# Need-ordered first iterations, a two-pair part first, and the row scale moved onto the gate in the last part of each FFN

## The edit

FFN parts are 2, 3, 3 and 3 pairs. The first iteration makes all four sums of block 6 first, in a tile of its own, and mixes blocks 4 and 7 later; in FFN 0 and 1 TensorE takes the first half of u1 and of u2 before the statistics, and VectorE the variance ahead of the mixes. The copy of the last hidden pair on ScalarE goes ahead of the weight unit of product 4. In the last part the row scale is put on the activated gate (`t2`), so that the down output is added to `h` in one operation. PSUM slots go round in the order 3, 1, 2, 0, and the count starts anew behind each FFN and at three more places. Shortened diff:

```diff
-PAIRS = (3, 3, 3, 2)
+PAIRS = (2, 3, 3, 3)
...
+TURN = (3, 1, 2, 0)
...
+            def ahead(n):
+
+                return TURN[(count[0] + n) % SLOTS]
+
             def group(name, reader=None, s=None):
 
                 if s is None:
-                    s = count[0] % SLOTS
+                    s = ahead(0)
                     count[0] += 1
                 free(s)
                 owner[s] = reader or ("dve", "rd:" + name)
...
@@ -697,14 +703,21 @@
                 bH, bL = blocks[f]
                 st = f"gu{f}0"
                 slots = {"g": (3, 1), "u": (2, 0)}
-                for i, p in enumerate(PLAIN):
-                    what, e = p[0], int(p[1]) - 1
+                runs = [("g1", None), ("g2", None)]
+                if f < 2:
+                    runs += [("u1", 0), ("u2", 0), ("u1", 1), ("u2", 1)]
+                else:
+                    runs += [("u1", None), ("u2", None)]
+                for p, only in runs:
+                    i, what, e = PLAIN.index(p), p[0], int(p[1]) - 1
                     b = XI[(1, 2)[e]]
-                    weights(U0[st] + i)
+                    if only == 1:
+                        if p == "u1":
+                            ffn_stats(f, 0)
+                    else:
+                        weights(U0[st] + i)
                     for j, k in ([(j, k) for k in range(KP) for j in range(2)] if p == "g1" else
-                                 [(j, k) for j in range(2) for k in range(KP)]):
-                        if p == "u1" and (j, k) == (1, 0) and f < 2:
-                            ffn_stats(f, 0)
+                                 [(j, k) for j in range(2) for k in range(KP) if only in (None, j)]):
                         if e == 0 and k == 0:
                             group(f"{st}:0:{what}{j}", ("dve", f"rd:{st}:0:{what}{j}"), slots[what][j])
                         if what == "g" and j == 0:
@@ -797,6 +810,7 @@
                                     done(ins, f"{st}:{4 * dg + d}")
                             if js[-1] < n - 1:
                                 done(ins, f"{st}:u{dg * n + js[-1]}")
+                count[0] = 0
...
@@ -1244,27 +1261,38 @@
                         on_dve(f"{st}:0:g{j}")
                         fn(nc.scalar.activation(t2[:, j, 0:T], t1[:, j, 0:T], ACT.Silu), f"{st}:0:silu{j}")
 
-                block6(f, 0)
-                block6(f, 1)
-                high(u + RING, f"{st}:0:g1.1")
-                if f > 2:
-                    root(f"f{f}", T)
-                block47(f, 0)
-                block6(f, 2)
-                block47(f, 1)
-                block6(f, 3)
-                high(u + 1 + RING, f"{st}:0:g2.1")
-                if f >= 2:
-                    silu()
-                block47(f, 2)
-                block47(f, 3)
                 if f < 2:
                     root(f"f{f}", T)
+                    high(u + RING, f"{st}:0:g1.1")
+                    on_pe(f"{st}:0:u1.1")
+                    for k in range(KP):
+                        block5(f, k, gain)
+                    for k in range(KP):
+                        block6(f, k)
                     silu()
-                high(u + 2 + RING, f"{st}:0:u1.1")
-                for k in range(KP):
-                    block5(f, k, gain)
-                high(u + 3 + RING, f"{st}:0:u2.1")
+                    high(u + 1 + RING, f"{st}:0:g2.1")
+                    high(u + 2 + RING, f"{st}:0:u1.1")
+                    block47(f, 0)
+                    block47(f, 1)
+                    high(u + 3 + RING, f"{st}:0:u2.1")
+                    block47(f, 2)
+                    block47(f, 3)
+                else:
+                    for k in range(KP):
+                        block6(f, k)
+                    high(u + RING, f"{st}:0:g1.1")
+                    if f > 2:
+                        root(f"f{f}", T)
+                    high(u + 1 + RING, f"{st}:0:g2.1")
+                    silu()
+                    block47(f, 0)
+                    block47(f, 1)
+                    high(u + 2 + RING, f"{st}:0:u1.1")
+                    for k in range(KP):
+                        block5(f, k, gain)
+                    high(u + 3 + RING, f"{st}:0:u2.1")
+                    block47(f, 2)
+                    block47(f, 3)
                 return f"{st}:0"
 
             def gating(f, part, it, before):
@@ -1299,12 +1327,14 @@
                         silu(1)
                     elif p == 4:
                         silu(0)
+                    if p == 4 and it == PAIRS[part] - 1:
+                        hidden_high(f, f"{st}:{it}")
                     high(u + i + RING, f"{st}:{it}:{p}.1")
                     if p == 1 and before:
                         hidden_high(f, before)
-                if f == 2 and part == 0 and it == 1:
-                    on_dve("var:kv")
-                    fn(nc.scalar.activation(sd[:, :], var[:, :], ACT.Abs_reciprocal_sqrt), "sd:kv")
+                    if f == 2 and (part, it, p) == (1, 0, 3):
+                        on_dve("var:kv")
+                        fn(nc.scalar.activation(sd[:, :], var[:, :], ACT.Abs_reciprocal_sqrt), "sd:kv")
                 return f"{st}:{it}"
 
             def hidden_high(f, name):
@@ -1324,7 +1354,6 @@
                             before = first_gating(f, own_gain)
                         else:
                             before = gating(f, part, it, before)
-                    hidden_high(f, before)
                     st = f"dn{f}{part}"
                     for dg in range(2):
                         steps = down_steps(n, dg, part)
@@ -1346,10 +1375,10 @@
                         act.wait_ge(s_x[k // 2], 16)
                     plain_block(0, k, ("ffn1_norm",))
             high(2)
-            for k in range(KP):
-                square(0, k)
+            square(0, 0)
+            square(0, 1)
             high(3)
-            for k in range(KP, KD):
+            for k in range(2, KD):
                 square(0, k)
             high(4)
             for k in range(KP):
@@ -1667,17 +1696,16 @@
 
             def sum6(f, k, gain):
 
+                on_act(f"u:f{f}:{k}")
+                do(V.scalar_tensor_tensor(sixes[f][:, k, :], d5s[f][:, k, :], gcol(*gain, k), u12s[f][:, k, :],
+                                          ALU.mult, ALU.add), f"t6:f{f}:{k}")
+
+            def sum47(f, k, gain):
+
                 t = mixes[f][k % 2]
-                on_act(f"u:f{f}:{k}")
                 if k >= 2:
                     on_act(f"x47h:f{f}:{k - 2}")
-                do(V.scalar_tensor_tensor(t[:, 2, :], d5s[f][:, k, :], gcol(*gain, k), u12s[f][:, k, :],
-                                          ALU.mult, ALU.add), f"t6:f{f}:{k}")
-
-            def sum47(f, k, gain):
-
-                t = mixes[f][k % 2]
-                do(V.scalar_tensor_tensor(t[:, 0, :], rows(f, KP + k)[:, 0, :], gcol(*gain, KP + k), t[:, 2, :],
+                do(V.scalar_tensor_tensor(t[:, 0, :], rows(f, KP + k)[:, 0, :], gcol(*gain, KP + k), sixes[f][:, k, :],
                                           ALU.mult, ALU.subtract))
                 do(V.scalar_tensor_tensor(t[:, 1, :], rows(f, k)[:, 1, :], gcol(*gain, k), u12s[f][:, k, :],
                                           ALU.mult, ALU.subtract), f"t7:f{f}:{k}")
...
+
                 own()
-                sum47(f, k, gain)
-                block6(f, k)
+                for k in ks:
+                    sum47(f, k, gain)
+                for k in ks:
+                    block47(f, k)
 
...
@@ -1745,12 +1774,16 @@
                 do(V.tensor_tensor(like(out, T), slot(name, T), like(rs[:, 0:T], T), ALU.mult),
                    "rd:" + name, *names)
 
+            folded = {f"gu{f}{len(PAIRS) - 1}:{it}:s0" for f in range(5) for it in range(PAIRS[-1])}
+
             def up_first(f, name):
 
                 T = ftok(f)
                 TH = T // 2
                 on_pe(name + ":4.1")
                 on_act(name + ":silu0")
+                if name + ":s0" in folded:
+                    own(name + ":s0")
                 do(V.tensor_tensor(m[:, :, 0:TH], halves(C.slot.get(name + ":x", 0), T), t2[:, :, 0:TH], ALU.mult),
                    "rd:" + name + ":x", name + ":m")
 
@@ -1774,38 +1807,54 @@
                         do(V.tensor_tensor(pairs(t1[:, j, 0:T]), halves(C.slot.get(f"{name}:g{j}", 0), T), r, ALU.mult),
                            f"rd:{name}:g{j}", f"{name}:g{j}")
 
+                def ups():
+                    for j in range(2):
+                        on_pe(f"{name}:u2.{j}")
+                        on_act(f"{name}:silu{j}")
+                        do(V.scalar_tensor_tensor(pairs(m[:, j, 0:T]), halves(C.slot.get(f"{name}:u{j}", 0), T), -1.0,
+                                                  pairs(t2[:, j, 0:T]), ALU.mult, ALU.mult),
+                           f"rd:{name}:u{j}", *([f"{name}:m"] if j else []))
+
                 own()
-                mix(f, 0, gain)
-                mix(f, 1, gain)
```

(128 more changed lines are left out.)

## The computation

```python
h = h + 0.5 * swiglu(rmsnorm(h, ffn1_norm[l]), w_gate, w_up, w_down)   # FFN 0 and 2
h = h + pool_mixer(u, ...)            # l = 0;  mla_attention(u, ...) for l = 1
h = h + 0.5 * swiglu(rmsnorm(h, ffn2_norm[l]), w_gate, w_up, w_down)   # FFN 1 and 3
...
hf = rms_norm(x, ffn_norm_g[l]) @ w_ffn_in[l]                          # FFN 4
gt, up = jnp.split(hf, 2, axis=-1)
x = x + (jax.nn.silu(gt) * up) @ w_ffn_out[l]
```

## Baseline

| engine | busy us | share of the span |
|---|---|---|
| TensorE matmul | 2462.3 | 95% |
| TensorE weight load | 2234.8 | 87% |
| VectorE | 1525.8 | 59% |
| ScalarE | 1474.3 | 57% |
| GpSimd | 419.1 | 16% |

### Its profile

The page is one execution under the profiler, slowest core; times in us unless marked ns, Lnnn a source line. Parts: engine busy times, 40 slices in busy tenths (PEclk is TensorE's granted clock), DMA queues, the critical chain, the costliest instruction groups (busy, mean ns, idle before and its releaser), DMA issues.

```text
span 2580.2 us, 40125 instructions
## 1 busy us (share of the span) xinstructions
PE 2462.3 (95%) x16270; PEld 2234.8 (87%) x16270; DVE 1525.8 (59%) x2070; ACT 1474.3 (57%) x1911; POOL 419.1 (16%) x437
## 2 busy tenths in 40 slices
PE   6999988999999899999999999899989999999999
PEld 6999988999999898997678999866767888899898
DVE  6565556565566765566565655563896323556555
ACT  6474456644756645657556546554755645566454
POOL 0111110101111111111001111111565111011111
PEclk8999999999999999999999999999999999999999
DMA  5776783666868577877227678765444788586776
GB/s 170 182 186 172 182 209 78 154 172 162 205 170 200 134 183 188 210 176 189 65 58 195 158 187 212 187 153 128 116 103 116 178 193 191 122 212 160 192 188 156
DMA packets 250793, 425.35 MB, mean 165 GB/s; under 512 B 13025, under 2 KB 171361, under 8 KB 250609
## 3 DMA queue, kind: packets, MB, share of 16 engines
q0 software_dynamic: 53568, 195.06, 40.7%
q1 hardware_dynamic: 197040, 227.72, 27.3%
HBM read 225.60 MB, written 2.10 MB: 88 GB/s over the span
## 4 chain that ended last, share of the span: by engine, by line
PE 76%; DVE 14%; ACT 5%; issue 3%; DMA 2%; SPq 0%; DVEq 0%; ACTq 0%
PE ps L653 36%; PE ps L770 34%; DVE conv L2148 4%; DVE m L1887 1%; DVE wS L1617 1%; PE ps L1033 1%; PE ps L717 1%; ACT wL L1163 1%; ACT wH L1164 1%; DMA raw<-in_w_dq 1%; PE ps L947 1%; PE ps L934 1%; DVE h L1892 1%; PE ps L824 1%; ACT wH L1159 1%
## 5 line engine op out<-in xcount | busy, mean ns | idle before, releaser
L770 PE MATMUL ps<-xbH,wH 128*128 128x256 f32 (+1 forms) x2800 | 791.2, 283 | 23.4 <-DVE xbL L1665 11.5
L770 PE MATMUL ps<-xbH,wL 128*128 128x256 f32 (+1 forms) x2800 | 788.6, 282 | 0.0
L770 PE MATMUL ps<-xbL,wH 128*128 128x256 f32 (+1 forms) x2800 | 788.3, 282 | 0.0
L593 POOL DMA_DIRECT2D wL<-raw x372 | 321.6, 864 | 2127.8 <-ACT wL L1163 2098.4
L1163 ACT ACTIVATE wL<-raw 128x1024 fp32r<-128x1024 f32 x372 | 393.6, 1058 | 352.0 <-PE ps L653 190.4
L770 PEld LDWEIGHTS ps<-xbH,wH 128*128 128x128 f32 x2800 | 528.1, 189 | 28.3 <-DVE xbL L1665 12.0
L770 PEld LDWEIGHTS ps<-xbH,wL 128*128 128x128 f32 x2800 | 528.5, 189 | 0.0
L770 PEld LDWEIGHTS ps<-xbL,wH 128*128 128x128 f32 x2800 | 527.6, 188 | 0.4
L1159 ACT ACTIVATE wH<-wS 128x1024 fp32r<-128x1024 f32 x200 | 212.7, 1064 | 511.8 <-DVE wS L1617 502.7
L1164 ACT ACTIVATE wH<-raw 128x1024 fp32r<-128x1024 f32 x375 | 393.1, 1048 | 2.7 <-DMA raw<-in_ffn_w_gate 2.5
L653 PE MATMUL ps<-aH,wH 128*128 128x264 f32 (+1 forms) x1232 | 350.7, 331 | 13.2 <-DVE aL L1762 13.2
(11 more groups left out here) (291 smaller groups left out, 3296.3 us busy)
## 6 DMA issues: line engine op xcount, KB each, us to landing
wL<-raw POOLq DMA_DIRECT2D x372, 512.0 KB, 5.8
raw<-in_ffn_w_gate SPq DMA_DIRECT2D x88, 512.0 KB, 6.7
raw<-in_ffn_w_up SPq DMA_DIRECT2D x88, 512.0 KB, 6.5
raw<-in_ffn_w_down SPq DMA_DIRECT2D x88, 512.0 KB, 5.3
raw<-in_w_in SPq DMA_DIRECT2D x56, 512.0 KB, 3.9
raw<-in_w_ffn_in SPq DMA_DIRECT2D x44, 512.0 KB, 5.2
raw<-in_w_ffn_out SPq DMA_DIRECT2D x22, 512.0 KB, 4.8
raw<-in_w_o SPq DMA_DIRECT2D x12, 512.0 KB, 5.3
```

The lines of the kernel that those rows point to most:

```text
L593: nc.gpsimd.dma_start(wL[:, u % RING, :], raw[:, UNITS[u].raw % RAW, :], accum_op=ALU.add).then_inc(lo_in[u % RING], 16)
L770: ins = nc.tensor.matmul(ps[:, 2 * s + j, 0:TH], lhs, rhs, start=p in (1, 5, 2) and k == q == 0, stop=p in (2, 3, 4) and k == KP - 1 and q ...
```

## Forecast, written ahead of the run

TensorE, busy 2462.3 of 2580.2 us, was taken as the bound, so only its 118 us standing still and lowered clock could yield: 17 + 10 + 11 + 6 + 3 = 47 us, from 2586.5 to about 2540 us, between 2527 and 2557.

## On the chip

The edit saved 1.5% of the run time.

The changed kernel takes 2546.05 us (median of four runs, 2544.93 to 2554.20) against 2586.38 us: a ratio of 0.985, 95% interval 0.983 to 0.988, so 38 us by the ratio. Run once more on another chip, it gave 0.987 (0.984 to 0.990). The profiled execution is the longest of its four, 2554.20 us, so its trace accounts for 28.1 us of span (2580.2 to 2552.1); 27 us of them are idle time of TensorE, 117.9 us before and 90.9 after.

What follows compares the result with a forecast made beforehand.

Steps and rivals of the forecast that it cites:

- The last hidden pair's copy goes first: 11 us: FFN ends, two last parts: ScalarE's hidden copy ahead of a late weight load removes 11 of TensorE's 13.2 us wait.
- The next stage waits 17.0 us for the last down outputs; the fused output saves 5 us, and 1 at the end: FFN ends: dropping one of two 0.7 us operations and its hand-over per output saves 5 us, 1 at kernel's end.
- 25 us of waits for the variance fall by 23; put-off work costs 3 us in each of the two FFNs: net 17: First iterations, first two FFNs: 23 of 24.9 us variance waits go; late blocks 4, 7 cost 3 us each; net 17.
- In the other three FFNs 10 us of waits for block 5 go: First iterations of the other three FFNs: 11.5 us of block 5 waits go, 1.5 come back: 10 us gained.
- Fewer stops give back 3 us of clock: Stretches with stops, granted clock 0.89 to 0.96: fewer TensorE stops raise it, giving back 3 us.
- The way to the other side: After every first iteration VectorE lags, TensorE waits 10 us more than charged in each of five FFNs: 2590 us; slower 0.03.
- a beginning rated at 27 us: First iterations of all FFNs: claimed gain of 17 us in the first two and 10 in the other three.
- an end rated at 17 us and some clock: FFN ends: claimed 11 us from the hidden copy, 6 from the fused output, plus part of the 3 us clock.

## Afterwards

### Why the forecast time came out near, and its steps did not

The main cause of the 38 us is at the ends of the FFNs, where the forecast had put the smaller part. In the traces, from the first of the last down products to the next FFN, the five ends together are 35.1 to 36.5 us shorter for the same work. The beginnings, from an FFN's first matmul to the end of its first down products, are between 3.2 us shorter and 3.4 us longer, and the steady stretches between 5.0 to 6.2 us longer. The largest single piece at the ends is the place of one ScalarE copy, the high part of the last hidden pair: put back behind a weight unit, it made the kernel 15 us slower. The rest is shared by the PSUM slot order and the fused down output. The beginnings came out even because two parts of the change work against each other there: the new order of the first iteration gained, and the short first part cost.

- **"The last hidden pair's copy goes first: 11 us."** Right in mechanism, low in size. The copy stood on ScalarE behind a weight unit whose load landed late, and TensorE waited 13.2 us in two FFNs. With the copy put behind that unit again, in a kernel with parts of 3, 3, 3, 2 pairs, the 13.1 us of waits were back and the kernel was 15 us slower (2555.1 against 2541.3 us on two chips, ratios 0.989 and 0.983), with ends 19.9 us longer. The longer last part has no share in this: with the copy first the waits are gone with two pairs last too.
- **"The next stage waits 17.0 us for the last down outputs; the fused output saves 5 us, and 1 at the end."** The waits fell to 2.3 us. The fused output's share was sized about rightly: without it the ends are 5.3 us longer in one pair of traces and 6.7 in another, and the last end, behind which nothing follows, is 0.7 us shorter with it. The times (2551.8 us without it) do not tell the two kernels apart. The step that failed is one that was left out: the order of the PSUM slots was in the diff, and the forecast gave it nothing. With the fused output taken away and the slot order kept, the waits for the last down outputs were 4.6 us, so that the greater part of the fall from 17.0 needs no fused output. With the slots in the order 0, 1, 2, 3, each stage behind an FFN opens with the slot that comes free last; the changed kernel then took 2567.6 us, 19 to 25 us more by the ratios, and its ends were 14.9 us longer. That order is worse than the one of the kernel before, so this is no measure of the gain over it. By itself the new order is no gain at the ends: alone on the kernel before it gave 5 us, only 1.1 of them there, as TensorE then waited 10.3 us for the next input (5.3, 3.8 and 1.2), which VectorE had not made yet.
- **"25 us of waits for the variance fall by 23; put-off work costs 3 us in each of the two FFNs: net 17."** The first half was right: 24.9 us became 1.6. The second half is the step that failed. What was put off cost 10.0 us of wait in each of the two, and in FFN 0 the clock was 0.50 in the stretch of 5 us in which the wait ended and 0.72 in the next. The reason was not seen: ScalarE copies the bank of each product before TensorE may go on in it, and these copies stand in ScalarE's queue behind the high parts of the blocks that VectorE makes late. TensorE went on 0.10 us after such a copy, and with this copy moved ahead it started that product at 44.21 us instead of 53.79. Net, the beginnings of FFN 0 and 1 together came out 4.7 us longer in one trace of the changed kernel and 0.5 us shorter in another; without the short first part they were 3.4 us shorter, still not 17.
- **"In the other three FFNs 10 us of waits for block 5 go."** They went, and 12.2 us of the new kind came in the same place (32.2 less the two of 10.0). The three beginnings are 1.3 and 2.7 us shorter, summed, in the two traces, and 7.6 us shorter with parts of 3, 3, 3, 2 pairs. So the size was not far off for the order of the first iteration alone, though the waits were only exchanged for others; where all of the 7.6 us come from was not traced. The order of the first iteration does matter beside the short first part, as the forecast did not see: put back alone, it cost 24 to 29 us (2572.4 us, ratio 0.997), most of it in FFN 2 to 4, where the first down products then ran into VectorE's backlog.
- **The short part first** had no term in the forecast. It was a loss: with parts of 3, 3, 3, 2 pairs and all else as changed the kernel took 2541.3 us against 2550.0 on the same chip. The beginnings are 7.8 us shorter that way and the ends the same 842.9 us. With the short part the first down products come one iteration sooner behind the backlog.
- **"Fewer stops give back 3 us of clock."** Not seen as such: TensorE's busy time over the whole span fell by 1.1 us, from 2462.3 to 2461.2, and changes in its pace of matmuls that occur at full granted clock are larger than that.
- **The way to the other side**, VectorE falling behind after each first iteration, is what happened in kind. With the short first part it cost about what the first iterations gained, and not 10 us an FFN beyond it.

The sum, 47 us against 38 measured, came near by luck: a beginning rated at 27 us, of which 11.0 came with the order alone and 3.2 or nothing with the short first part, and an end rated at 17 us and some clock, of which 35 came, made up for each other.

Moving ScalarE's copies early did not give the beginnings back. With product 1's copy early TensorE stood 8.8 us at the next copy, and the kernel took 2557.2 us. With both early it stood at the third, ScalarE being busy 9.88 of 10 us, and lost the rest in the first down products: 19.2 us of waits against 5.7, and 2558.1 us against 2550.0. So no single copy sets the pace there. That the rate at which ScalarE, VectorE and the loads make weight units sets it fits these rows, but no run varied that rate. Why both copies early is slower than none, and not just the same, stays open.

### What to carry to other kernels

When work is put off on an engine that serves its queue in order, look at what small service for TensorE stands behind it in that queue, on the other engines too: a bank's copy or a down output behind a late load held TensorE here each time. At a handover between stages, take the PSUM slots in the order in which they come free, and see that the next input is made as soon; the order alone brought 5 us here. Put no short part where a backlog is still being worked off: here it cost 8.7 us.

### What was not expected of the hardware

The profile's name for a wait was wrong where it mattered most: the 10.0 us were put down to a VectorE operation that ended 0.15 us after TensorE had gone on (53.94 against 53.79), and the true releaser, a ScalarE copy, had ended 0.10 us before. The end of each candidate has to be held against the start of the waiter.

The kernel before spread more than expected, from 2569.15 to 2590.62 us in 16 runs on one chip, so that differences under some 5 us were read here from stages of the traces and not from run times.

One source of such a spread shows in the traces. Two stretches of the kernel before, in the second and the third part of FFN 2, hold the same kind of matmuls at the same granted clock (us, PE busy, PEld, DVE, ACT, POOL, granted clock, DMA, GB/s):

```profile
931.00:988.00 57.00, 56.53 (x499) 56.36 (x499) 40.10 (x48) 41.62 (x49) 9.98 (x12) 1.00 0.78 187
1022.00:1081.00 59.00, 58.53 (x499) 58.36 (x498) 40.27 (x48) 42.11 (x50) 10.27 (x12) 1.00 0.78 183
```

Here 499 matmuls of one kind took 57 us and 499 took 59 us. From the start of one to the start of the next it is 113 ns in the one stretch and 118 ns in the other. Both paces occur in FFN 2 to 4 in the trace of every kernel here, each for whole stretches at a time. TensorE was in the faster pace for more of the trace with product 1's copy early than in either trace of the changed kernel, and for hardly any of the trace with the old first iterations. So some microseconds between two traces or two runs can be this pace and not the change. What chooses it stays open.
